# Four more slots for raw weights, laid over the attention's memory, for the feed-forward part of a decoder layer

**Profile.** One profiled execution on the slowest core, in us unless ns is written; L12 is line 12 of the kernel. 1 busy time (PEld: TensorE's weight loads), 2 busy tenths in 40 slices (PEclk: granted clock), 3 DMA queues, 4 the chain that ended last, 5 costly groups with the idle time before them and its releaser, 6 DMA issues.

```text
span 638.9 us, 6503 instructions; the slowest of 8 cores (621.4 to 638.9 us)
## 1 busy us (share of the span) xinstructions
PE 576.5 (90%) x2547; PEld 367.6 (58%) x2547; DVE 515.9 (81%) x459; ACT 405.6 (63%) x330; POOL 0.2 (0%) x4
## 2 busy tenths in 40 slices
PE   4799999999999979999999999888888888978984
PEld 4695566555775545656575655454455545545552
DVE  4587977555576898899998999888887988888796
ACT  4358855543456766767876677766666666666663
POOL 0000000000000000000000000000000000000000
PEclk9988888888889997999999999999999999998998
DMA  8999999995559997999999999999999999999991
GB/s 192 336 341 309 348 337 350 346 316 200 195 217 297 340 341 264 319 343 344 320 346 337 344 343 347 342 335 340 337 347 334 345 348 341 344 325 345 342 310 34
DMA packets 30920, 200.30 MB, mean 313 GB/s; under 512 B 3622, under 2 KB 5030, under 8 KB 7528
## 3 DMA queue, kind: packets, MB, share of 16 engines
q1 hardware_dynamic: 30730, 199.63, 92.3%
q10 hardware_dynamic: 160, 0.26, 0.1%
HBM read 199.35 MB, written 0.52 MB: 313 GB/s over the span
## 4 chain that ended last, share of the span: by engine, by line
PE 41%; DMA 39%; DVE 10%; ACT 5%; issue 3%; SPq 2%; DVEq 0%; ACTq 0%
PE psum L447 30%; DMA raw<-in_w_gate_up 17%; DMA raw<-in_w_down 16%; DVE wl L316 7%; DMA raw<-in_w_mix 5%; ACT wh L311 4%; PE psum L718 2%; DMA raw<-in_x_all 2%; PE psum L566 2%; PE psum L542 2%; SPq L385 2%; PE psum L694 1%; PE psum L543 1%; DVE y L1241 1%; PE psum L576 1%
## 5 line engine op out<-in xcount | busy, mean ns | idle before, releaser
L316 DVE TENSOR_TENSOR wl<-raw,wh 128x2048 fp32r<-128x2048 f32 (+1 forms) x203 | 420.3, 2084 | 109.1 <-ACT wh L311 108.1
L311 ACT CAST wh<-raw 128x2048 fp32r<-128x2048 f32 (+1 forms) x203 | 351.0, 1743 | 185.7 <-PE psum L447 69.4
L447 PE MATMUL psum<-wh,x1h 128*66 128x512 f32 x352 | 141.2, 401 | 11.3 <-DVE wl L316 9.8
L447 PE MATMUL psum<-wl,x1h 128*66 128x512 f32 x352 | 139.6, 397 | 0.0
L447 PE MATMUL psum<-wh,x1l 128*66 128x512 f32 x352 | 139.4, 396 | 0.0
L447 PEld LDWEIGHTS psum<-wh,x1h 128*66 128x66 f32 x352 | 48.6, 138 | 53.1 <-DVE wl L316 14.0
L718 PE MATMUL psum<-wh,acts 128*128 128x512 f32 x168 | 69.6, 414 | 6.2 <-DVE wl L316 6.2
L447 PEld LDWEIGHTS psum<-wh,x1l 128*66 128x66 f32 x352 | 48.4, 138 | 33.9 <-issue 1.0
L718 PE MATMUL psum<-wl,acts 128*128 128x512 f32 x168 | 67.0, 399 | 0.0
L447 PEld LDWEIGHTS psum<-wl,x1h 128*66 128x66 f32 x352 | 48.6, 138 | 29.9 <-issue 1.0
L447 PE MATMUL psum<-wh,xth 128*68 128x512 f32 (+1 forms) x112 | 49.2, 440 | 0.0
(11 more groups left out here) (161 smaller groups left out, 438.5 us busy)
## 6 DMA issues: line engine op xcount, KB each, us to landing
raw<-in_w_gate_up SPq DMA_DIRECT2D x88, 1024.0 KB, 24.9
raw<-in_w_down SPq DMA_DIRECT2D x43, 1024.0 KB, 25.9
raw<-in_w_mix SPq DMA_DIRECT2D x24, 1024.0 KB, 26.1
raw<-in_w_out SPq DMA_DIRECT2D x16, 1024.0 KB, 7.2
raw<-in_w_q SPq DMA_DIRECT2D x4, 1024.0 KB, 20.4
raw<-in_w_uq SPq DMA_DIRECT2D x3, 1024.0 KB, 29.3
raw<-in_x_all SPq DMA_DIRECT2D x8, 256.0 KB, 8.1
raw<-in_x_all SPq DMA_DIRECT2D x2, 1024.0 KB, 12.9
```

The costliest lines, as they stand in the source:

```text
L311: nc.scalar.copy(wh[:, s % SPLIT, a:b], raw[:, slot(s), a:b]).then_inc(split_hi, 1)
L316: nc.vector.tensor_tensor(wl[:, s % SPLIT, a:b], raw[:, slot(s), a:b], wh[:, s % SPLIT, a:b].bitcast(F32), ALU.subtract).then_inc(split_lo, 1)
L447: ins = pe.matmul(dst, v(k), w[:, k, :], start=(first and k == 0 and q == 0), stop=(last_ and k == 3 and q == 2))
```

**Old kernel.**

| | us |
|---|---|
| timed, three runs | 629.38 median (629.11 to 630.71) |
| profiled execution, span of the slowest core (core 6; its page gives no other time) | 638.9 |
| profiled execution, spans of cores 0 to 5 | 621.4 to 625.6 |
| core 0: span | 623.6 |
| slowest core: PE busy | 576.5 (90%) |
| slowest core: VectorE busy | 515.9 (81%) |
| slowest core: ScalarE busy | 405.6 (63%) |
| HBM read | 199.35 MB |

**Reference program.**

```python
mix = hybrid_mixer(x, positions, w_in, ...)         # 8 latent-attention heads + 1024 convolution channels, then w_out
x = layer_norm(ALPHA * x + mix, ln1_g, ln1_b)
gu = causal_dwconv(x @ w_gate_up, ffn_conv_w)       # w_gate_up 2048 x 11264, 3 taps
g, u = gu[..., :5632], gu[..., 5632:]
x = layer_norm(ALPHA * x + (silu(g) * u) @ w_down, ln2_g, ln2_b)    # w_down 5632 x 2048
```

**Change tried.** The ring gets four more slots, `raw_more`, which lie in the feed-forward part's memory over attention tiles that nothing reads after the values product of the heads (`heads_out`, `ov_done`). Up to place 53 of the order of loads the ring has ten slots as before; from place 54 on, which is the third last stage of the output projection, it has fourteen. Places 54 to 57 go to the new slots and wait for `ov_done`; place 58 follows place 44 in its slot, and so on. The tiles of the attention and of the feed-forward part are put in another order, so that those still read after `ov_done` don't lie under the new slots. `res` now lies over `total` and `acts`.

```diff
 RAW = 10
+MORE = 4
+MORE_FROM = place(S_FFN) - 3
+RING = RAW + MORE
+
+def slot_at(p):
+    if p < MORE_FROM:
+        return p % RAW
+    q = (p - MORE_FROM) % RING
+    return RAW + q if q < MORE else (MORE_FROM + q - MORE) % RAW
+
+def laps_at(p):
+    if p < MORE_FROM:
+        return p // RAW
+    i = slot_at(p)
+    first = 0 if i >= RAW else (MORE_FROM - i + RAW - 1) // RAW
+    return first + (p - MORE_FROM) // RING
+
+def previous_in_slot(p):
+    if p < MORE_FROM:
+        return p - RAW
+    q = p - MORE_FROM
+    return p - RING if q >= RING else (MORE_FROM - RAW + q - MORE if q >= MORE else -1)
...
-        res = sb("res", [ROWS, D_MODEL])
...
+            res = mx_sb("res", [ROWS, D_MODEL])
+            mixh = mx_sb("mixh", [P, KT, ROWS], F32R)
+            mixl = mx_sb("mixl", [P, KT, ROWS], F32R)
...
+            mx_sb("mixer_rest", [P, 48])
...
+            raw_more = ff_sb("raw_more", [P, MORE, STAGE])
+
+        def raw_at(p):
+            i = slot_at(p)
+            return raw[:, i, :] if i < RAW else raw_more[:, i - RAW, :]
...
-        raw_landed = [sem(f"raw_landed{j}") for j in range(RAW)]
+        raw_landed = [sem(f"raw_landed{j}") for j in range(RING)]
...
         def landed_at(p):
-            return raw_landed[p % RAW], 16 * (p // RAW + (p % RAW >= EARLY))
+            i = slot_at(p)
+            return raw_landed[i], 16 * (laps_at(p) + (i >= EARLY))
...
             def wait_free(p):
-                last = p - RAW
-                if last == UK_PLACE:
+                last = previous_in_slot(p)
+                if p >= MORE_FROM and last < 0:
+                    sp.wait_ge(ov_done, 1)
+                elif last == UK_PLACE:
                     sp.wait_ge(qa_done, 1)
                 elif last == UV_PLACE:
                     sp.wait_ge(ov_done, 1)
...
```

More of the change, by code:

```diff
@@ L165, in mx_sb @@
                 return sb(name, shape, dt, mixer_only)
+            res = mx_sb("res", [ROWS, D_MODEL])
+            mixh = mx_sb("mixh", [P, KT, ROWS], F32R)
+            mixl = mx_sb("mixl", [P, KT, ROWS], F32R)
+            turned = mx_sb("turned", [P, 2, HEADS * ROPE])
+            cqt = mx_sb("cqt", [P, QT, ROWS])
+            cqh = mx_sb("cqh", [P, QT, ROWS], F32R)
+            cql = mx_sb("cql", [P, QT, ROWS], F32R)
+            qrt = mx_sb("qrt", [ROPE, Q_ALL])
+            qat = mx_sb("qat", [P, KVT, Q_ALL])
+            kvg = mx_sb("kvg", [P, KV_RANK])
+            cosines, sines = (mx_sb(n, [P, GROUPS, ROPE]) for n in ("cosines", "sines"))
+            pos = mx_sb("pos", [P, GROUPS], I32)
+            pos_f = mx_sb("pos_f", [P, GROUPS])
+            q_sq = mx_sb("q_sq", [ROWS, 3])
+            kv_sq = mx_sb("kv_sq", [P, 3, TT])
+            soft = mx_sb("soft", [Q_MAX, 4, BLOCKS])
+            mx_sb("mixer_rest", [P, 48])
             xt = mx_sb("xt", [P, KT, XROWS])
@@ L168, in hybrid_layer @@
             xtl = mx_sb("xtl", [P, KT, XROWS], F32R)
-            mixh = mx_sb("mixh", [P, KT, ROWS], F32R)
-            mixl = mx_sb("mixl", [P, KT, ROWS], F32R)
             mask_r = mx_sb("mask_r", [ROWS, SEQ], F32R)
             pick_r = mx_sb("pick_r", [ROWS, Q_ALL], F32R)
-            kvg = mx_sb("kvg", [P, KV_RANK])
-            pos = mx_sb("pos", [P, GROUPS], I32)
-            pos_f = mx_sb("pos_f", [P, GROUPS])
             angles = mx_sb("angles", [P, 4, GROUPS, ROPE])
[L177 to L182, removed]
             ctok = mx_sb("ctok", [P, TT, KV_RANK])
@@ L185, in hybrid_layer @@
             krt = mx_sb("krt", [ROPE, SEQ])
-            turned = mx_sb("turned", [P, 2, HEADS * ROPE])
             qnt = mx_sb("qnt", [P, Q_ALL])
-            qrt = mx_sb("qrt", [ROPE, Q_ALL])
-            qat = mx_sb("qat", [P, KVT, Q_ALL])
-            soft = mx_sb("soft", [Q_MAX, 4, BLOCKS])
         with ExitStack() as ffn_only:
@@ L193, in ff_sb @@
                 return sb(name, shape, dt, ffn_only)
+            total = ff_sb("total", [P, WIDE])
+            acts = ff_sb("acts", [P, 2, 4, 2 * OWN], F32R)
             x1t = ff_sb("x1t", [P, KT, ROWS])
@@ L201, in hybrid_layer @@
             a_wide = ff_sb("a_wide", [P, 4, 2 * OWN])
[L202 to L207, removed]
+            raw_more = ff_sb("raw_more", [P, MORE, STAGE])
+        def raw_at(p):
+            i = slot_at(p)
+            return raw[:, i, :] if i < RAW else raw_more[:, i - RAW, :]
+        uk = raw_at(UK_PLACE).rearrange("p (h r) -> p h r", r=KV_RANK)
+        uv = raw_at(UV_PLACE).rearrange("p (k n) -> p k n", k=KVT)
         psum = ctx.enter_context(nc.psum_tensor("psum", [P, 8, 512], F32))
@@ L302, in landed_at, with raw_of @@
         def landed_at(p):
-            return raw_landed[p % RAW], 16 * (p // RAW + (p % RAW >= EARLY))
-        def slot(s):
-            return place(s) % RAW
+            i = slot_at(p)
+            return raw_landed[i], 16 * (laps_at(p) + (i >= EARLY))
+        def raw_of(s):
+            return raw_at(place(s))
         def high_of_piece(s, n):
@@ L310, in high_of_piece @@
             nc.scalar.wait_ge(*landed(s, n))
-            nc.scalar.copy(wh[:, s % SPLIT, a:b], raw[:, slot(s), a:b]).then_inc(split_hi, 1)
+            nc.scalar.copy(wh[:, s % SPLIT, a:b], raw_of(s)[:, a:b]).then_inc(split_hi, 1)
         def low_of_piece(s, n):
@@ L315, in low_of_piece @@
             nc.vector.wait_ge(split_hi, pieces_to(s, n))
-            nc.vector.tensor_tensor(wl[:, s % SPLIT, a:b], raw[:, slot(s), a:b], wh[:, s % SPLIT, a:b].bitcast(F32),
+            nc.vector.tensor_tensor(wl[:, s % SPLIT, a:b], raw_of(s)[:, a:b], wh[:, s % SPLIT, a:b].bitcast(F32),
                                     ALU.subtract).then_inc(split_lo, 1)
@@ L371, in load_unsplit @@
                 wait_free(p)
-                sp.dma_start(raw[:, p % RAW, :], source).then_inc(raw_landed[p % RAW], 16)
+                sp.dma_start(raw_at(p), source).then_inc(raw_landed[slot_at(p)], 16)
             def load(s, source):
@@ L380, in load @@
                 else:
-                    sp.dma_start(raw[:, slot(s), 0:length(s)], source).then_inc(raw_landed[slot(s)], 16)
+                    sp.dma_start(raw_of(s)[:, 0:length(s)], source).then_inc(raw_landed[slot_at(place(s))], 16)
             def load_piece(s, n, source):
                 a, b = pieces(s)[n]
-                sp.dma_start(raw[:, slot(s), a:b], source[:, a:b]).then_inc(piece_landed[s][n], 16)
+                sp.dma_start(raw_of(s)[:, a:b], source[:, a:b]).then_inc(piece_landed[s][n], 16)
             for g in range(EARLY // 2):
@@ L693, in whole_products @@
                     pe.wait_ge(*landed(s, k))
-                    last = pe.matmul(bank(B_DOWN[n]), a_wide[:, k, :], raw[:, slot(s), k * 512:(k + 1) * 512],
+                    last = pe.matmul(bank(B_DOWN[n]), a_wide[:, k, :], raw_of(s)[:, k * 512:(k + 1) * 512],
                                      start=False, stop=(k == 3))
```

**Predicted.** Taken as bound by weight transfers where the change acts: 2.8 to 3.3 us idle behind the norm plus about 0.5 from the early start, so 3.5 us off 629.4, giving 625.9 us, range 623.8 to 629.0.

**Outcome.** The changed kernel takes 626.90 us (median; 626.38 to 628.84) against 629.38, so 2.5 us less. The spans of its profiled execution run from 615.2 to 626.8 us; core 0, read here as before, took 616.6.

What follows compares the result with a forecast made beforehand.

Steps and rivals of the forecast that it cites:

- That the transfers set the end: Middle and late feed-forward part: weight loads end core 0's chain, DMA engines 1.00 busy from 350 to 600 us.
- 2.8 to 3.3 us idle behind the norm: After the first layer norm: idle DMA time, 2.8 us on core 0, 3.3 on core 1; four slots last 12.3 us.
- Another 0.5 us from the early start: From 175 to 180 us: 0.95 us of DMA time idle, perhaps half of it filled, about 0.5 us gained.
- That the lead is kept to the end: From the norm to the kernel's end: the lead gained is kept, since only loads set the end; the tail is unchanged.
- The way to slower: From 175 to 605 us: up to fourteen loads in flight cut the rate 1.3%, costing 5.6 us, 631.5 us; slower 0.05.
- The milder way to nothing: Around 250 to 340 us: nearly full VectorE sets the pace, the lead is given back; within 0.3% 0.15.

**Why the prediction was right.**

The main cause. Behind the first layer norm the DMA engines of each core were idle for 3.35 us (mean of eight cores; 2.6 on cores 0 to 3 alone), because the norm stops the splits, no slot comes free for 10.4 us, and ten slots did not hold enough issued loads to last through that. With fourteen the idle time is 0.0, and the kernel takes 626.9 us for 629.4 (ratio 0.9961, 0.9942 to 0.9980). Runs on another chip show it: with the four slots used once, and given up before the norm, the ratio to the kernel before was 1.0007 and the gap was back (2.2 us); with the same slots used once more, for the loads made during the norm, and ten slots after that, it was 0.9956 and the gap was gone (0.1 us).

- *That the transfers set the end, so that only their idle time can move it.* It fits what was measured. The DMA share is 1.00 from 350 to 600 us before and after, while VectorE has 213.5 of 250 us before and 216.5 after, and the chain of core 0 ends in loads in both. Most of the transfer time won at 230 us reaches the end, 380 us later.
- *2.8 to 3.3 us idle behind the norm, and four slots outlast it.* It held: 2.8 us on core 0 and 3.35 us as the mean were there, and none is left. That the two cores it was read from stand for eight was partly luck, since the cores range from 1.5 to 5.2 us. One slot would have filled most of it: on the other chip, where ten slots left 2.2 us, one more slot left 0.35 us, and the ratio was 0.9972.
- *Another 0.5 us from the early start at the end of the values product.* This term of the sum was mis-sized: it is nothing. The 5 us after the product have 0.5 us idle with the change and 0.4 without it; the four loads are issued only from 172.3 us on, the moment that the product ends on core 0. A lead that is given up before the norm is lost there, too: the run that kept the early start alone gained nothing (1.0007).
- *That the lead is kept to the end, and the tail behind the last load is unchanged.* It held for most of the lead: from the end of the values product to the end of the core it takes 444.3 us for 446.9 (means of eight cores), 2.7 us for the 3.35 taken out (2.1 for 2.6 on cores 0 to 3). What follows the last landing took 14.4 us before and 14.5 after. Whether the missing 0.7 us were lost on the way is open: while the DMA engines were moving, they moved 339.6 GB/s before and 339.3 after, a difference of 0.1% or 0.4 us, and on the other chip the time from the product to the last landing fell by more than the idle time (3.4 us for 2.1 with the four slots used twice).
- *The way to slower, 1.3% less rate by more loads in flight.* A fall of that size isn't there: 0.1% from the values product to the last landing, and 0.2% from 320 to 590 us (341.3 and 340.5 GB/s). That a load takes 32.8 us from issue to landing, for 24.9, is the longer line before it.
- *The milder way to nothing, that VectorE sets the pace between 250 and 340 us and gives the lead back.* It isn't seen: with the change the DMA share from 250 to 350 us is 1.00 on every core, with VectorE busy for 95 to 96 of the 100 us.
- *The other causes that could have made the gain.* The new places of the tiles in memory gave 1.0004 by themselves. The depth of the ring in the rest of the feed-forward part adds nothing that the runs show: with ten slots again there, the ratio was 0.9956.

The Trainium skill, in DMA: Bandwidth & Descriptors, section Specifications, gives about 358 GB/s as the HBM limit of one core. From 350 to 600 us the cores here moved 337 to 342 GB/s, before and after, with a DMA share of 0.99 to 1.00; that is 4 to 6% below the Trainium skill's figure, and the sums above go by the measured rate.

The 2.5 us measured lie 1.0 us below the 3.5 forecast. Half of that is the term for the early start, which was nothing. The other half is not accounted for, and it is within what the times can tell: the interval of the ratio reaches from 1.3 to 3.7 us.

**What to carry to other kernels.**

Where transfers set the end, look for the stretch in which the consumer stops, and compare how long the queue gets no free slot (10.4 us here) with how long the loads issued by then last; the slots needed are about the difference divided by the time of one load. Here a load takes 3.1 us (1.05 MB at 341 GB/s); where the idle time was 2.2 us, one slot took out all but 0.35 us, and where it was 3.35 us, four took out all. More buffer memory was worth something only while it held loads when the consumer stopped; given up before that, it gained nothing (ratio 1.0007). A longer time from issue to landing, 32.8 us for 24.9, was no loss, because the line was longer and the rate nearly the same.

**What the runs showed that was not expected.**

Shrinking a ring costs again: in the run with fourteen slots up to place 81 of the order of loads and ten after, the DMA engines were idle for 0.8 us as the mean of the cores, most of it between 260 and 280 us, although no norm stops the splits there. The queue stops instead: place 81 waits for the split of place 67, but place 82 for that of place 72, five splits later, and on core 0 that was one wait of 14.5 us. In the time it doesn't show: 0.8 us is 0.13%, less than the interval of the ratio (0.9935 to 0.9977) can tell.
